# First modulation of a ten-sub-layer kernel: order of transfers, split of the groups between VectorE and TensorE, and the form of the matmuls

## What was changed

- The groups are split four (1, 3, 5, 7) to TensorE and four (0, 2, 4, 6) to VectorE. TensorE's groups now take the two conditioning columns as the stationary operand and 256 weight columns as the moving one, so the sums come out as two rows; ScalarE copies these, and TensorE transposes them back into columns.
- Transfers: x is queued after the first four groups; ctx and the half of `crow` that later sub-layers use come after the first projection's weights. GpSimd's `ada` transfers wait until the last group has landed.
- TensorE makes the bias rows first; ScalarE copies them out right after its wait for x. The squares of x are summed between TensorE's second and third group.
- All of the context's normalisation moves: ScalarE's squares after h, TensorE's sum after three column tiles of the first projection, VectorE's reciprocal after the scalings of x and ahead of those of the context.

```diff
@@ -52,7 +52,8 @@
 ADA_N = MODC // P
 FIRST_GATE = 2 * D // P
 FIRST_N = FIRST_GATE // 2
-BY_PE = (0, 3, 6)
+BY_PE = (1, 3, 5, 7)
+BY_DVE = (0, 2, 4, 6)
 ADA_SLOTS = 3
 
 
...
@@ -309,6 +313,10 @@
                      h[:], rec[:, 0:8])[n]
             return place.rearrange("p a b -> p (a b)")
 
+        def first_rows(i):
+
+            return bias[0:2, 2 + i].rearrange("p a b -> p (a b)")
+
         ctx_row = att[:, 0:4].rearrange("p a b -> p (a b)")
 
         block = ctx.enter_context(nc.Block())
@@ -317,16 +325,16 @@
         @block.sync
         def _(sp):
             sp.dma_start(cols[:], I["cols"]).then_inc(s_cols_dma, 16)
-            sp.dma_start(crow[:], I["crow"]).then_inc(s_crow_dma, 16)
+            sp.dma_start(crow[:, 0], I["crow"][:, 0]).then_inc(s_crow_dma, 16)
             sp.dma_start(ctx_row, I["crow_ctx"]).then_inc(s_crow_dma, 16)
-            sp.dma_start(x[:], I["x"]).then_inc(s_x_dma, 16)
-            sp.dma_start(rec[:, 8:16], I["ctx"]).then_inc(s_ctx_dma, 16)
             for dst, src in ((vec[:], I["vec"]), (ada_b[:], I["ada_b"]), (ident[:], I["ident"]), (bias[0:QKD, 0], I["rope"]), (bias[0:QKD, 1, 0, 0:QKD], I["rot"]),
                              (sil[0:BUCKETS], I["onehot"]), (work[0:BUCKETS], I["relb"])):
                 sp.dma_start(dst, src).then_inc(s_tables_dma, 16)
             for n in range(FIRST_N):
                 src = I["ada_pe"][BY_PE.index(n)] if n in BY_PE else I["ada_first"][n]
                 sp.dma_start(first_weights(n), src).then_inc(s_ada_first_dma[n], 16)
+                if n == 3:
+                    sp.dma_start(x[:], I["x"]).then_inc(s_x_dma, 16)
 
             def load(ph, i, j):
 
@@ -342,6 +350,9 @@
                 whole = ph.nb // SLOTS if ph.nb >= 3 * SLOTS else 1
                 for j in range(min(SLOTS, ph.nb)):
                     load(ph, 0, j)
+                if ph.name == (0, "in_a"):
+                    sp.dma_start(rec[:, 8:16], I["ctx"]).then_inc(s_ctx_dma, 16)
+                    sp.dma_start(crow[:, 1], I["crow"][:, 1]).then_inc(s_crow2_dma, 16)
                 if whole > 1:
                     with sp.Fori(1, whole) as i:
                         for j in range(SLOTS):
@@ -372,6 +383,7 @@
             pool.memset(ones[:], 1.0).then_inc(s_fills, 1)
             pool.memset(eps[:, 0:1], 1e-6).then_inc(s_fills, 1)
             pool.memset(eps[:, 1:2], 1e-5).then_inc(s_fills, 1)
+            pool.wait_ge(s_ada_first_dma[FIRST_N - 1], 16)
             for n in range(ADA_N * len(subs) - FIRST_GATE):
                 if n >= ADA_SLOTS:
                     pool.wait_ge(s_ada_used, n - ADA_SLOTS + 1)
@@ -395,7 +407,7 @@
             act.wait_ge(s_cols_dma, nth(act, s_cols_dma))
             A(csil[:], cols[:], ACT.Silu).then_inc(s_silu_c, 1)
             act.wait_ge(s_crow_dma, nth(act, s_crow_dma, 2))
-            A(crow[:], crow[:], ACT.Silu)
+            A(crow[:, 0], crow[:, 0], ACT.Silu)
             A(ctx_row, ctx_row, ACT.Silu).then_inc(s_silu_rows, 1)
             act.wait_ge(s_fills, nth(act, s_fills, 3))
             act.wait_ge(s_bound_logits, nth(act, s_bound_logits))
@@ -544,16 +556,15 @@
                 before = unit0[s, FIRST_PHASE[kind]] - 1
                 if s == 0:
                     act.wait_ge(s_x_dma, nth(act, s_x_dma))
-                    act.wait_ge(s_ctx_dma, nth(act, s_ctx_dma))
+                if s == 0:
+                    bias_rows_out()
                 if s < FIRST2:
                     squares(sq, x, before if s else None)
                     deviation()
                 if kind == "mla":
-
-                    squares(sq, rec[:, 8:16])
-                    act.wait_ge(s_rstd_made, nth(act, s_rstd_made))
-                    deviation()
-                    bias_rows_out()
+                    for i in range(2):
+                        act.wait_ge(s_first_rows, nth(act, s_first_rows))
+                        A(first_rows(i), lin[i][0:2], ACT.Copy).then_inc(s_first_rows_taken, 1)
 
                 act.wait_ge(s_modulation_ready, nth(act, s_modulation_ready))
                 for k in range(KD):
@@ -568,10 +579,16 @@
                             act.wait_ge(s_x_new, nth(act, s_x_new))
                         A(h[:, k], x[:, k], ACT.Identity, scale=scale, bias=shift).then_inc(s_h_ready, 1)
                 if kind == "mla":
+                    act.wait_ge(s_ctx_dma, nth(act, s_ctx_dma))
+                    squares(sq, rec[:, 8:16])
+                    act.wait_ge(s_rstd_made, nth(act, s_rstd_made))
+                    deviation()
                     for k in range(KD):
                         act.wait_ge(s_x_scaled, nth(act, s_x_scaled))
                         ins = A(rec[:, k], rec[:, 8 + k], ACT.Identity, bias=modc[:, k:k + 1])
                     ins.then_inc(s_context_ready, 1)
+                    act.wait_ge(s_crow2_dma, nth(act, s_crow2_dma))
+                    A(crow[:, 1], crow[:, 1], ACT.Silu).then_inc(s_silu_rows, 1)
                     cq, ckv = proj[:, 12:15], proj[:, 15:19]
                     kpe = proj[64:96, 19:21]
                     u = unit0[s, "in_a"]
@@ -680,6 +697,8 @@
                     if m >= ADA_N * len(subs) - FIRST_GATE:
                         return
                     s, b = divmod(m + FIRST_GATE, ADA_N)
+                    if s == FIRST2 and b == 0:
+                        dve.wait_ge(s_silu_rows, nth(dve, s_silu_rows))
                     dve.wait_ge(s_ada_dma[m % ADA_SLOTS], (m // ADA_SLOTS + 1) * 16)
                     w = ada_ring[m % ADA_SLOTS][:]
                     V.tensor_tensor_reduce(w, w, crow[:, 0 if s < FIRST2 else 1],
@@ -705,10 +724,10 @@
                         dve.wait_ge(s_dve_chain, nth(dve, s_dve_chain))
             def first_sums():
 
-                dve.wait_ge(s_first_summed, nth(dve, s_first_summed))
+                dve.wait_ge(s_first_turned, nth(dve, s_first_turned))
                 for c, total in enumerate((sums[:, 0, 0:16], sums_ctx[:])):
-                    ps = lin[2][:, c:12:2].rearrange("p (n m) -> p n m", m=2)
-                    total = total.rearrange("p (n m) -> p n m", m=2)[:, 0:7:3]
+                    ps = lin[2][:, c:16:2].rearrange("p (n m) -> p n m", m=2)
+                    total = total.rearrange("p (n m) -> p n m", m=2)[:, BY_PE[0]:8:2]
                     ins = V.tensor_copy(total, ps)
                 ins.then_inc(s_dve_chain, 1)
                 dve.wait_ge(s_dve_chain, nth(dve, s_dve_chain))
@@ -1042,10 +1061,9 @@
             for s, kind in enumerate(subs):
                 if s == 0:
                     dve.wait_ge(s_silu_rows, nth(dve, s_silu_rows))
-                    first_products((1, 2))
+                    first_products(BY_DVE[0:3])
                     make_rstd(rstd[:])
-                    make_rstd(yab[:, 0])
-                    first_products((4, 5, 7))
+                    first_products(BY_DVE[3:4])
                     first_sums()
                     modulation(0)
                 elif s < FIRST2:
@@ -1059,6 +1077,7 @@
                     V.tensor_scalar(x[:], x[:], ALPHA, None, ALU.mult).then_inc(s_dve_chain, 1)
                     dve.wait_ge(s_dve_chain, nth(dve, s_dve_chain))
                 if kind == "mla":
+                    make_rstd(yab[:, 0])
                     for k in range(KD):
                         V.scalar_tensor_tensor(rec[:, 8 + k], rec[:, 8 + k], modc[:, 8 + k:9 + k], yab[:, 0],
                                                ALU.mult, ALU.mult).then_inc(s_x_scaled, 1)
@@ -1161,16 +1180,27 @@
                     tiles_merged[0] += 1
                 return h[:, k]
 
-            def first_modulation():
-
-                for i, n in enumerate(BY_PE):
+            def first_modulation(groups):
+
+                for n in groups:
+                    i = BY_PE.index(n)
                     pe.wait_ge(s_ada_first_dma[n], 16)
+                    for k in range(KD):
+                        ins = mm(lin[i // 2][0:2, i % 2 * T:i % 2 * T + T], csil[:, 0:2, k],
+                                 first_weights(n)[:, k * T:(k + 1) * T], start=k == 0, stop=k == KD - 1)
+                    if i % 2:
+                        ins.then_inc(s_first_rows, 1)
+
+            def first_turned():
+
+                for i in range(len(BY_PE)):
+                    if i % 2 == 0:
+                        pe.wait_ge(s_first_rows_taken, nth(pe, s_first_rows_taken))
                     for m in range(2):
-                        for k in range(KD):
-                            at = (m * KD + k) * P
-                            ins = mm(lin[2][:, 4 * i + 2 * m:4 * i + 2 * m + 2], first_weights(n)[:, at:at + P],
-                                     csil[:, 0:2, k], start=k == 0, stop=k == KD - 1)
-                ins.then_inc(s_first_summed, 1)
+                        at = i % 2 * T + m * P
+                        ins = nc.tensor.transpose(lin[2][:, 4 * i + 2 * m:4 * i + 2 * m + 2],
```

(25 more changed lines are left out.)

## The computation

```python
def ada(cvec, w, b):                      # w: 1024 x 6144
    return jnp.split(jax.nn.silu(cvec) @ w + b, 6, axis=-1)

sh1, sc1, g1, sh2, sc2, g2 = ada(c, ada_w[0], ada_b[0])
csh1, csc1, cg1, csh2, csc2, cg2 = ada(c_ctx, ada_w[0], ada_b[0])
h_l = rmsnorm(x, norm1_g[0]) * (1 + sc1) + sh1
h_c = rmsnorm(ctx, norm1_g[0]) * (1 + csc1) + csh1
out_l, _ = even_mixer(h_l, h_c, ...)      # p_lat = h_l @ w_in, p_ctx = h_c @ w_in, q/k/v, attention, conv, @ w_o
x = x + g1 * out_l
```

## The kernel as it stood

| what | us |
|---|---|
| median of three runs (lowest to highest) | 2437.64 (2434.12 to 2443.67) |
| profiled execution, its own time | 2438.27 |
| span of the profiled execution | 2436.5 |
| PE / DVE / ACT busy in the span | 2289.1 / 784.1 / 344.5 |
| copy of the first modulation's TensorE sums by VectorE (L712), start | 53.13 |
| first projection matmul (L1131), start | 59.02 |
| reciprocal for the context (L743, yab), duration | 1.75 |
| eight scalings of the context (L1063), duration | 3.25 |
| one copy of a bias row by ScalarE (L409), duration | 0.60 |
| reciprocals of the latents (L766), start | 141.84 |

### Profiler output for the unedited kernel

How to read it: one execution, slowest core, us unless ns; L and a number is a source line. 1 busy time by engine, 2 the same in 40 slices (tenths; PEclk the granted TensorE clock), 3 DMA queues, 4 the chain that set the end, 5 groups by cost and what they waited for, 6 DMA issues and landing times.

```text
span 2436.5 us, 24331 instructions
## 1 busy us (share of the span) xinstructions
PE 2289.1 (94%) x10418; PEld 1922.1 (79%) x10418; DVE 784.1 (32%) x1419; ACT 344.5 (14%) x603; POOL 118.8 (5%) x231
## 2 busy tenths in 40 slices
PE   5976699999999999998999999999999999989997
PEld 4842488886888888887778888888888778878886
DVE  6487234411344124402551344301000454230001
ACT  2132310002100000002322010001000232210000
POOL 0200001100011001100000011000000000000000
PEclk8986999999999999999999999999999999999999
DMA  8741048852488468842343458642434243333431
GB/s 345 281 169 52 1 165 318 298 181 107 157 315 303 178 246 305 307 164 107 123 168 120 157 216 323 242 175 104 160 121 160 104 156 128 129 123 138 154 126 65
DMA packets 60879, 438.07 MB, mean 180 GB/s; under 512 B 7008, under 2 KB 8544, under 8 KB 38656
## 3 DMA queue, kind: packets, MB, share of 16 engines
q1 hardware_dynamic: 27968, 318.45, 35.0%
q0 software_dynamic: 32256, 117.45, 13.5%
q10 hardware_dynamic: 576, 1.05, 0.1%
HBM read 434.83 MB, written 2.10 MB: 179 GB/s over the span
## 4 chain that ended last, share of the span: by engine, by line
PE 87%; DVE 7%; DMA 3%; ACT 1%; issue 1%; SPq 0%; DVEq 0%; ACTq 0%
PE lin L1131 77%; DMA ada_ring<-in_ada 3%; PE lin L1360 2%; PE pstat L1143 1%; DVE xc L806 1%; PE small_ps L1379 1%; PE small_ps L1534 1%; PE small_ps L1275 1%; DVE rstd L743 1%; DMA big<-in_ada_first 1%; DVE ada_ring L685 1%; PE lin L1317 1%; PE small_ps L1195 1%; PE lin L1325 1%; DVE sq L806 1%
## 5 line engine op out<-in xcount | busy, mean ns | idle before, releaser
L1131 PE MATMUL lin<-h,ring 128*128 128x256 f32 x6464 | 1420.9, 383 | 34.4 <-ACT h L569 24.2
L1131 PEld LDWEIGHTS lin<-h,ring 128*128 128x128 f32 x6464 | 1237.3, 192 | 214.9 <-issue 41.4
L1131 PE MATMUL lin<-big,ring 128*128 128x256 f32 x2112 | 457.4, 379 | 7.3 <-DVE big L1075 7.3
L1131 PEld LDWEIGHTS lin<-big,ring 128*128 128x128 f32 x2112 | 400.8, 190 | 63.9 <-DVE big L1075 9.7
L685 DVE CUSTOM_DVE_ANT_0 ada_ring<-ada_ring,crow 128x1024 f32<-128x1024 f32 x224 | 270.1, 1223 | 138.5 <-DMA ada_ring<-in_ada 137.5
L1075 DVE TENSOR_TENSOR big<-sil,lin 128x256 f32<-128x256 f32 x132 | 55.6, 421 | 539.2 <-ACT sil L650 539.1
L753 DVE SCALAR_TENSOR_TENSOR x<-lin,mod,x 128x256 f32<-128x256 f32 x80 | 38.7, 484 | 554.0 <-PE lin L1131 554.0
L378 POOL DMA_DIRECT2D ada_ring<-in_ada x224 | 118.3, 528 | 1436.3 <-DVE sums L685 1426.6
L650 ACT ACTIVATE sil<-lin 128x256 f32<-128x256 f32 x132 | 50.7, 384 | 742.8 <-PE lin L1131 742.6
L663 ACT ACTIVATE sq<-xc 128x512 f32<-128x512 f32 x24 | 14.5, 630 | 443.5 <-DVE xc L1089 443.5
L1143 PE MATMUL pstat<-sq,ones 128*128 128x256 f32 x176 | 43.4, 402 | 33.5 <-ACT sq L424 24.0
(11 more groups left out here) (235 smaller groups left out, 1112.7 us busy)
## 6 DMA issues: line engine op xcount, KB each, us to landing
ring<-in_w SPq DMA_DIRECT2D x66, 2048.0 KB, 8.7
ada_ring<-in_ada POOLq DMA_DIRECT2D x224, 512.0 KB, 7.0
ring<-in_w SPq DMA_DIRECT2D x48, 1408.0 KB, 6.1
ring<-in_gates SPq DMA_DIRECT2D x12, 2048.0 KB, 8.0
ring<-in_mproj SPq DMA_DIRECT2D x8, 2048.0 KB, 8.1
ring<-in_mtok SPq DMA_DIRECT2D x4, 2048.0 KB, 7.5
ring<-in_branch SPq DMA_DIRECT2D x4, 2048.0 KB, 7.6
ring<-in_wout SPq DMA_DIRECT2D x4, 2048.0 KB, 7.5
```

The costliest lines, as they stand in the source:

```text
L1131: ins = mm(dst, w[:, lo:lo + m], rhs(k), start=k == 0, stop=k == nk - 1)
```

## A guess before measuring

VectorE's ada blocks were taken to bound the latents' start: first block from 60.56 to about 72 us, blocks still 81 us, so latents 10 to 12 us later, unabsorbed. Forecast 2448 us, range 2438 to 2458.

## Timing with the edit

Run time went up by 0.69%.

The changed kernel takes 2452.41 us (median of 7 runs, 2450.18 to 2458.64) where the kernel before, measured beside it, takes 2435.86 us (median of 7). The ratio is 1.0069, 95% interval 1.0053 to 1.0085, so it is slower by 0.5% to 0.9%.

A forecast was written before the change was run, and what follows sets the result against it.

The forecast's parts named there:

- VectorE's 32 ada blocks: Ahead of the latents' reciprocal at 141.84 us: VectorE, working through these from 60.56 us on, comes last and sets the end.
- the moved normalisation of the context: Context's squares behind three lat sums (12 us), taking 3.7 us, then reciprocal 1.75 and scalings 3.25, before VectorE's first ada block.
- The likeliest class: Whole kernel: a time within 0.5% of before, chance 0.54; slower by over 0.5% had 0.42, faster 0.04.
- the delay of the latents: At the latents' reciprocal: start 10 to 12 us later, with nothing after them absorbing it.
- The first block: VectorE's first ada block, after the context's reciprocal and scalings: moves from 60.56 to about 72 us.
- the 81 us of ada blocks: VectorE's stretch of ada blocks: meets the same competing weights, with three blocks ready at once as before.
- The gain of the transfers: Kernel start: about 4 MB no longer ahead of the first weights, 10 us at 420 GB/s.
- TensorE's start on its groups: After the bias rows: ScalarE sees x at 22 us, then four copies of 0.60 us with their issues, 26 us.
- the groups, the sum of squares, copies and transposes: TensorE from 26 us: five sums of about 3.7 us, some 3 us of low clock, copies, transposes; sums at about 49 us.
- The head start: TensorE's projection starts at about 51 us, not 59.02; some 6 us idle behind the context uses this up.

## Review

### Why the prediction was right, and where it missed

**The main cause, forecast and shown.** The prediction said that VectorE's 32 ada blocks set when the latents start, and that the moved normalisation of the context would start them later. In the changed kernel VectorE idled 14.32 us for TensorE's sum of the context's squares, which stood behind three column tiles of the projection; the first block started at 73.50 us instead of 60.56 and the latents at 156.23 us instead of 141.84. With six blocks put into that idle stretch the kernel took 2440.12 us instead of 2452.41; with the sum put back ahead of the projection, and all else as changed, 2441.98 us; with the move alone on the kernel before, 2457.46 us. The kernel before takes 2435 to 2436 us.

VectorE did not pass over the wait, though three blocks were in its ring: their transfers, issued at 34.23 us, took 11.7 us to land (median), and from 60 to 70 us nothing moved. The Trainium skill, in "PSUM — Partial Sum Buffer", section "Engine vs sequencer instructions", says that VectorE's queue is strictly first in, first out; the idle 14.32 us with the ring full agree.

**The likeliest class, missed.** Most of the chance, 0.54, was on a change within 0.5%, and 0.42 on slower by more, at 2448 us; measured were 2452.41 us and a ratio of 1.0069. The direction and the mechanism were right and the time lay within the range of 2438 to 2458; the delay of the latents was mis-sized, 10 to 12 us forecast and 14.4 measured. Two terms of it were too small. The first block was put at about 72 us and came at 73.50, chiefly because the projection, put at about 51 us, began at 52.20. And "the 81 us of ada blocks" became 82.5: the next 2 MB of projection weights were now issued 9.3 us after the first block (82.84 us), where before it was 17.8 us (78.35), and one block then came after a wait of 9.00 us, where the longest wait before was 6.3. In the two kernels with the sum put back and with the move alone, too, these weights left 10.5 and 9.5 us after the first block, and the blocks took 83.6 and 82.9 us. That fits, but the weights were not moved by themselves.

**The gain of the transfers, near the forecast, and it did not matter.** The prediction gave 10 us for the 4 MB taken from ahead of the first weights. The first group of weights landed at 13.3 us (issued 5.69, landed 7.6 later) against 22.2 before (7.22 and 15.0), 8.9 us sooner. The last group landed at 33.9 us (10.21 and 23.7) against 39.6 (15.14 and 24.5), only 5.7 us sooner: x, 1 MB, now stands in among the groups. But neither engine began its groups when the weights came: VectorE's first product started at 27.11 us, 2.3 us later than before (24.85), and TensorE's at 29.24.

**TensorE's start on its groups, mis-sized.** The prediction had TensorE begin its groups at 26 us, behind the bias copies; it began at 29.24. Left out was that VectorE waits for x before its own small tables: these started at 23.33 us, ScalarE's exponential of them at 25.47, and only then did the bias copies start that TensorE waits for. What follows was put too high: the groups, the sum of squares, copies and transposes took 20.6 us (29.24 to 49.87) where 23 had been allowed. Partly by luck, then, the sums came at 49.87 us where about 49 was forecast.

**The head start, rightly judged as used up.** The prediction said that TensorE's idle time behind the context would use up its head start on the projection. It idled 6.27 us there (about 6 forecast). In the changed kernel TensorE and ScalarE were ready for the latents at 142.48 us, 4.5 us later than before, though the projection had begun 6.8 us sooner: to the idle time come the sum of squares, 3.6 us, and a slower next tile, 5.15 us instead of 3.62, at a granted clock of 0.61 from 74 to 78 us. But even without that gap the head start is worth nothing here: with the sum put back, TensorE and ScalarE were ready for the latents at 131.08 us and VectorE came at 144.73.

**Left open.** With the sum put back the kernel stays at a ratio of 1.0034 to before (1.0019 to 1.0049). Its sums come 2.5 us sooner than before (50.60 against 53.13), but the wait of 1.01 us and the reciprocal of 1.75 us for the context still stand behind them, so its blocks start no sooner (60.93 against 60.56); they take 83.6 us instead of 81.1, and whether the earlier weights of the projection crowd them was not tried. In the profiled execution of the changed kernel another 1.4 us (15.9 of span against 14.47) appear late, in the second token mixer and the sub-layer behind it. The profile of the kernel with six blocks in the idle stretch, whose latents start only 0.6 us later than before, shows the same 1.4 us there; both had a granted clock of 0.91 from 1880 to 1960 us where the kernel before had 0.96. The cause stays open.

### What to carry to other kernels

Before moving a small dependent step to a later place in an in-order engine's program, look at what stands behind it: here a reciprocal of 1.75 us, placed ahead of 32 blocks of unrelated work and behind 12 us of another engine's tiles, held all of that work back. Of two chains that meet, shorten the one that comes last: here it was VectorE's blocks, not the first modulation. Fill a known wait with work whose data are there, since a full ring also stops its own transfers.

### What the runs showed of the hardware

Two stretches in which TensorE was nearly equally busy were granted different clocks. From 40 to 50 us the kernel before, whose groups have the weights stationary and two moving columns, kept TensorE busy for the whole stretch at a granted clock of 0.50 (1.2 GHz):

```profile
40.00:50.00 10.00, 10.00 (x48) 10.00 (x48) 9.86 (x17) 0.00 (x0) 0.00 (x0) 0.50 1.02 418
```

The changed kernel, with two stationary and 256 moving columns, in the same stretch:

```profile
40.00:50.00 10.00, 9.43 (x48) 4.42 (x46) 8.19 (x15) 1.53 (x3) 0.00 (x0) 1.00 1.04 416
```

It was granted 1.00 (2.4 GHz). The context's move alone, with the old form, showed 0.50 there too; the two kernels with the new form and the blocks or the sum moved showed 1.00. The form was not changed by itself. This clock did not delay the first sums before the change: TensorE's groups were done at 50.16 us, and VectorE came to their sums only at 53.13, behind its own products.

The four bias-row transfers, 256 KB each, took 13.4 us to land (median) in the changed kernel where they had taken 2.0. They now leave from 26.19 us on, while the weights use the DMA engines fully (share 1.01 from 20 to 40 us); before, they left from 52.82 us on, at a share of 0.47. With the context's move alone, at a share of 0.49, they took 3.3 us. The load was not changed by itself. The Trainium skill, in "DMA: Bandwidth & Descriptors", section "Issuing engines are not separate DMA queues", says that transfers issued by different engines interleave on the same 16 DMA engines; these landing times agree.
